# One decoder forward pass: the expert stage computed dense, with a gate matrix from one-hot matmuls, in place of gathering each token's own expert rows

## The chip, the cores and the metric

The kernel runs on one core of one Trainium2 chip. The metric is device microseconds (us) of one execution, the median over several runs; smaller is better. The core has four engines that compute, each with its own instruction stream: TensorE (PE in the profile, with its weight loads as PEld), VectorE (DVE), ScalarE (ACT) and GpSimd (POOL). SyncE (SP) issues most of the DMA transfers; GpSimd issues the gathers. The streams meet only where one waits for a semaphore that another raises.

## The reference

256 tokens of width 1024 pass through a first layer (mixer, then the expert stage), then through two more layers (a gated linear attention layer and a sparse attention layer, each with a memory attention and a feed-forward part). The change touches the expert stage alone, which is this, for two blocks of 128 tokens:

```python
N_KEYS = 128; N_EXPERTS = N_KEYS * N_KEYS; PEER_HEADS = 8; PEER_HALF = 128; PEER_TOPK = 16
q = (hb @ w_q).reshape(PEER_TOKEN_BLOCK, PEER_HEADS, 2, PEER_HALF)
s = jnp.einsum('thpc,hpkc->thpk', q, sub_keys).astype(jnp.float32)
top_s, top_i = lax.top_k(s, PEER_TOPK)
cand_s = top_s[:, :, 0, :, None] + top_s[:, :, 1, None, :]
cand_i = top_i[:, :, 0, :, None] * N_KEYS + top_i[:, :, 1, None, :]
...
fin_s, fin_pos = lax.top_k(cand_s, PEER_TOPK)
idx = jnp.take_along_axis(cand_i, fin_pos, axis=-1)
gates = jax.nn.softmax(fin_s, axis=-1)
u = expert_u[idx]
act = jax.nn.gelu(jnp.einsum('thkd,td->thk', u, hb).astype(jnp.float32), approximate=False)
wts = (gates * act).astype(hb.dtype)
return jnp.einsum('thk,thkd->td', wts, expert_v[idx])
```

Each of 256 tokens picks 16 of 16,384 experts in each of 8 heads, 128 picks in all. An expert is one row of `expert_u` and one of `expert_v`, 1024 f32 each. Each table is 64 MiB (67.1 MB).

## The kernel before

Activations lie transposed, `xT[128, 8, 256]`: feature in tile k on the partitions, the 256 tokens in the free dimension. `hT` is the same after the norm. Weights stream through a ring of four slots in SBUF (`wring`, 1 MiB per slot used here): SP issues the loads in the order of the list `STREAM`, and a load waits until the slot's former content has been used. Matmul results go to four PSUM banks in turn (`bank`, the order is the list `GROUPS`) and to a fifth region of four banks, `wide`. `begin(stage)` waits until the bank is free, `done` says it is full. All matmuls are f32.

The order of instructions on each engine is written out by hand; there is no scheduler.

The expert stage runs over 16 units u, each one head of one block of 128 tokens. For a unit, VectorE selects the experts: `select(u, step)`, 13 steps of maximum, index and replace operations on the score rows, which end in the expert numbers `idx`. GpSimd then gathers, for each of the 16 picks r, one row of the joined table `uv` (U and V side by side, 2048 f32) into each of 128 partitions (one per token): 1 MiB per gather, line 503, into a ring of 8 buffers `G`. VectorE multiplies the U half with the tokens' rows and sums them to one dot product per token (line 1388). ScalarE takes Gelu, VectorE multiplies with the gate (line 1409), ScalarE builds a diagonal matrix from the weight (line 663), and TensorE adds diagonal times V half into `wide` (line 2110, four matmuls of 512 columns for a pair of picks). Then the `G` buffer is free (`v_used`) for the next gather:

```python
for r in range(TOPK):
    n = u * TOPK + r
    if n >= NBUF:
        pool.wait_ge(v_used, n - NBUF + 1)
```

Between the pairs of picks TensorE does other work of the stage (`between`): query projections of later heads, their scores, and the memory projections of the later layers. At the start the stage takes the tokens in two halves: `wout`, the norm and the first queries for tokens 0 to 127, and only then for tokens 128 to 255 (lines 1931, 1952), so that the first gathers start early. At the end, the sums are transposed back (line 2036) and added to `xT`, and the first projections of the next layer (`gla_lr`, `gla_qk0`, line 2053) run in two halves as well. The matmul that follows, in both kernels, is `gla_gate` (line 2220 here).

Of the kernel before, what the change touches and what calls it, by code (L numbers as in the profile page):

```python
# [5 lines left out]
S = 256  # L6
D = 1024
# [4 lines left out]
NBUF = 8  # L12
DEEP = 4
PAIRS = TOPK // 2
# [12 lines left out]
STREAM = [("win", 16, 2048), ("mix", 4, 2048), ("wout", 4, 2048), ("wq", 5, 2048),  # L27
          ("memkv", 4, 2048), ("glalr", 1, 128), ("glaqk", 3, 2048), ("glamq", 1, 2048), ("glav", 2, 3072), ("glag", 3, 2048),
# [4 lines left out]
for _name, _c, _w in STREAM:  # L33
# [3 lines left out]

GROUPS = [("mean_x", 1, DVE_), ("wina", 4, ACT_), ("mean_mem", 1, DVE_), ("bias", 2, ACT_), ("poolmap", 2, ACT_), ("mix", 8, DVE_),
          ("wout", 4, DVE_), ("mean_ffn", 1, DVE_), ("wqa", 1, DVE_), ("scores_a", 1, ACT_), ("woutb", 3, DVE_),
          ("wqb", 1, ACT_), ("scores_b", 1, ACT_), ("woutc", 1, DVE_), ("wqc", 1, ACT_), ("mean_ffn1", 1, DVE_), ("scores_c", 1, ACT_),  # L40
          ("wq3", 1, ACT_), ("scores_3", 1, ACT_), ("wq4", 1, ACT_), ("wqb1", 1, ACT_), ("scores_4", 1, ACT_),
          ("wq5", 1, ACT_), ("wqc1", 1, ACT_), ("scores_5", 1, ACT_), ("wq6", 1, ACT_), ("wqa1", 1, ACT_), ("scores_6", 1, ACT_),
          ("wq7", 1, ACT_), ("scores_ab1", 1, ACT_), ("scores_7", 1, ACT_), ("scores_c1", 1, ACT_),
          ("memkv", 4, ACT_),
          ("peer_back", 2, DVE_), ("gla_lr", 1, ACT_), ("mean_mix0", 1, DVE_), ("gla_qk0", 1, ACT_),
# [17 lines left out]
for _name, _c, _w in STREAM:  # L63
    for _s in range(_c):
        if _name == "win":
            USED.append(("group", GROUP0["wina"] + _s + 1) if _s < 4 else ("win", 7 * (_s - 3)))
        elif _name == "wq":
            USED.append(("group", GROUP0[("wqb1", "wqc1", "wq5", "wq6", "wq7")[_s]] + 1))
        elif _name == "wout":
            USED.append(("group", GROUP0["woutb"] + _s + 1 if _s < 3 else GROUP0["woutc"] + 1))  # L70
        elif _name in ("wout0", "wout1", "memkv", "kvc", "nsamq", "nsagl"):
# [21 lines left out]
for _name, _w in [("g_ffn", 8), ("g_final", 8), ("norm_mix", 16), ("norm_mem", 16), ("norm_ffn", 16),  # L93
                  ("kv_norm", 8), ("final_norm", 8), ("pool_scale", 4), ("conv_w", 12), ("ffn_w", 264), ("ffn_b", 88),
                  ("b_gate", 4), ("out_norm", 2), ("cmp_b1", 2), ("cmp_b2k", 1), ("cmp_b2v", 64), ("group_w", 512),
# [36 lines left out]
def program(nc, a, out):  # L132
# [4 lines left out]
    with ctx:  # L137
# [14 lines left out]
        zero = sb("zero", [128, 512], bf16)  # L152
        eps = sb("eps", [128, 1])
        rstd = sb("rstd", [128, S])
        AW = 31900
# [2523 lines left out]
```

## Time and profile before

| | us |
|---|---|
| median of 3 runs | 1613.24 |
| lowest and highest run | 1611.41, 1617.57 |
| span of the profiled execution | 1608.7 |
| TensorE busy in that span | 1490.8 |
| VectorE busy | 944.0 |
| GpSimd busy | 597.0 |
| ScalarE busy | 412.9 |

The span is the time from the first to the last instruction in one profiled execution. That execution's own time is not stated beside its span in the profile; its nearest stand-in is the median of the runs, 4.5 us more than the span. Rows of grouped instructions give the busy time of the group and the mean duration of one. Matmuls overlap, so the mean duration of one (379 ns, say) is longer than the distance from one to the next; the distance is the length of a run of matmuls divided by their number.

### The profile page before, as it was taken

What the parts mean: (1) busy time and instruction counts of PE and PEld (TensorE: products, weight loads), DVE (VectorE), ACT (ScalarE), POOL (GpSimd) and SP (SyncE); (2) the same over time, 40 slices, a digit from 0 to 9 for tenths busy, and PEclk for the clock granted to TensorE, in tenths of its full rate; (3) what the DMA queues carried; (4) which work ended last, traced back from release to release, by engine and by line L of the source; (5) the groups of instructions that cost most, each with busy time, mean ns of one, the idle gap of its engine ahead of it and who ended that gap; (6) DMA issues with size and microseconds to landing.
All of it is one profiled execution on the core that took longest, in us unless ns stands there. A gap on an engine that the chain in (4) does not pass through costs nothing.

```text
span 1608.7 us, 22053 instructions
## 1 busy us (share of the span) xinstructions
PE 1490.8 (93%) x7680; PEld 1122.0 (70%) x7682; DVE 944.0 (59%) x2391; ACT 412.9 (26%) x1006; POOL 597.0 (37%) x525
## 2 busy tenths in 40 slices
PE   8999899989899877777799999999999999999997
PEld 7999845554445323223247788999998888899997
DVE  5652587666766776676457734555553145555554
ACT  2110223222222232222115521121123145311112
POOL 4860234334344444443333105555520000455551
PEclk9999999999999999999999999999999999999999
DMA  8464699999999999999994227444424220544431
GB/s 334 157 232 166 256 427 427 426 411 427 427 423 426 425 427 427 427 427 390 426 399 163 76 100 283 166 163 170 139 107 156 105 79 1 213 168 157 157 130 39
DMA packets 63383, 420.63 MB, mean 261 GB/s; under 512 B 7340, under 2 KB 7788, under 8 KB 16812
## 3 DMA queue, kind: packets, MB, share of 16 engines
q0 software_dynamic: 38560, 277.19, 41.5%
q1 hardware_dynamic: 24736, 142.35, 24.8%
q8 instruction: 47, 0.77, 0.2%
q14 instruction: 40, 0.33, 0.1%
HBM read 417.28 MB, written 3.45 MB: 262 GB/s over the span
## 4 chain that ended last, share of the span: by engine, by line
PE 66%; DMA 20%; issue 5%; DVE 4%; POOL 3%; ACT 2%; SPq 0%; POOLq 0%; DVEq 0%
DMA arena<-uv_dram,arena 18%; PE bank L2309 15%; PE wide L2349 9%; PE wide L2110 9%; PE bank L1841 6%; PE bank L1867 4%; PE bank L1960 2%; PE bank L1931 2%; POOL arena L503 2%; PE bank L2476 2%; PE bank L1921 2%; PE bank L2277 2%; PE bank L1818 2%; ACT arena L663 1%; PE bank L2132 1%
## 5 line engine op out<-in xcount | busy, mean ns | idle before, releaser
L2110 PE MATMUL wide<-arena 128*128 128x512 f32 x1024 | 473.0, 609 | 95.7 <-ACT arena L663 95.5
L2110 PEld LDWEIGHTS wide<-arena 128*128 128x128 f32 x1024 | 189.7, 193 | 356.5 <-issue 194.2
L1388 DVE CUSTOM_DVE_ANT_0 arena<-arena,wide 128x1024 f32<-128x1024 f32 x256 | 312.5, 1221 | 191.4 <-DMA arena<-uv_dram,arena 186.5
L503 POOL DMA_INDIRECT arena<-uv_dram,arena x256 | 259.4, 1013 | 405.3 <-PE wide L2110 287.8
L663 ACT ACTIVATE arena<-arena 128x2 f32<-128x2 f32 (+4 forms) x205 | 72.2, 354 | 532.8 <-DVE arena L1388 413.4
L1602 DVE SCALAR_TENSOR_TENSOR arena<-arena,prm 128x255 f32<-128x255 f32 (+1 forms) x152 | 126.0, 849 | 55.6 <-ACT arena L663 55.5
L2349 PE MATMUL wide<-arena,wring 128*128 128x256 f32 x704 | 158.6, 379 | 0.0
L2349 PEld LDWEIGHTS wide<-arena,wring 128*128 128x128 f32 x704 | 130.9, 190 | 16.2
L1636 DVE TENSOR_TENSOR arena<-bank,arena 128x128 f32<-128x128 f32 x266 | 73.9, 290 | 105.2 <-PE bank L2309 101.6
L514 POOL TENSOR_TENSOR arena<-arena 128x512 f32<-128x512 f32 x15 | 20.2, 1349 | 280.8 <-ACT arena L663 280.1
L663 ACT ACTIVATE arena<-bank 128x128 f32<-128x128 f32 (+8 forms) x101 | 40.4, 402 | 303.2 <-PE bank L2309 104.5
L2309 PE MATMUL bank<-arena 128*128 128x128 f32 x912 | 108.0, 275 | 0.0
L530 POOL TENSOR_TENSOR arena<-wring 128x512 f32<-128x512 f32 x38 | 48.3, 1272 | 158.0 <-PE bank L2309 153.7
L2309 PEld LDWEIGHTS bank<-arena 128*128 128x128 f32 x912 | 104.9, 192 | 0.0
L663 ACT ACTIVATE arena<-cst,arena 128x128 f32<-128x128 f32 x256 | 88.8, 394 | 41.2 <-DVE arena L1409 40.5
L1841 PE MATMUL bank<-hT,wring 128*128 128x256 f32 x384 | 84.9, 380 | 1.6 <-DVE hT L1149 1.6
L1841 PEld LDWEIGHTS bank<-hT,wring 128*128 128x128 f32 x384 | 72.3, 190 | 12.2 <-DVE hT L1149 2.4
L2309 PE MATMUL bank<-hT,wring 128*128 128x128 f32 x608 | 80.2, 275 | 0.0
L2309 PEld LDWEIGHTS bank<-hT,wring 128*128 128x128 f32 x608 | 76.9, 192 | 2.0
L663 ACT ACTIVATE arena<-arena,prm 128x256 f32<-128x256 f32 x76 | 41.5, 593 | 113.9 <-DVE arena L1636 113.9
L1818 PE MATMUL bank<-arena,wring 128*128 128x256 f32 x224 | 51.7, 391 | 7.7 <-DMA wring<-win_dram 7.7
L533 POOL TENSOR_TENSOR arena<-arena,wring 128x512 f32<-128x512 f32 x38 | 54.5, 1435 | 0.0
(288 smaller groups left out, 2118.0 us busy)
## 6 DMA issues: line engine op xcount, KB each, us to landing
wring<-ffn_dram SPq DMA_DIRECT2D x43, 1024.0 KB, 5.0
wring<-ffn_dram SPq DMA_DIRECT2D x44, 512.0 KB, 3.5
wring<-win_dram SPq DMA_DIRECT2D x15, 1024.0 KB, 5.3
wring<-wout_dram SPq DMA_DIRECT2D x12, 1024.0 KB, 4.8
wring<-wq_dram SPq DMA_DIRECT2D x5, 1024.0 KB, 7.6
wring<-mix_dram SPq DMA_DIRECT2D x4, 1024.0 KB, 5.3
arena<-uv_dram,arena POOLq DMA_INDIRECT x256, 12.0
wring<-memkv_dram SPq DMA_DIRECT2D x4, 1024.0 KB, 9.4
```

Source lines behind the costliest of these rows:

```text
L503: pool.indirect_dma_start(out=G[:, n % NBUF, :], out_offset=None, in_=a["uv"], in_offset=bass.IndirectOffsetOnAxis(ap=idx[:, u, r:r + 1], ...
L533: TT_(s2, s1, a11, ALU.subtract).then_inc(w_sums, 1)
L663: return nc.scalar.activation(o, i, func, scale=scale, **kw)
L1388: V.tensor_tensor_reduce(out=G[:, n % NBUF, 0:D], in0=G[:, n % NBUF, 0:D], in1=wide[:, 0:2, :].rearrange("p a b -> p (a b)"), scale=1.0, s ...
L1602: return V.scalar_tensor_tensor(out=fy[:, k % 2, c, sh:S], in0=src, scalar=w_, in1=fy[:, k % 2, c, sh:S], op0=ALU.mult, op1=ALU.add)
L1636: V.tensor_tensor(o, own, i, ALU.add).then_inc(joined, 1)
L1818: ins = MM(b[:, m * S:(m + 1) * S], w[:, (m * KT + k) * 128:(m * KT + k + 1) * 128], src[:, k, :], start=k == 0 and m == 0, stop=k == KT - ...
L1841: ins = MM(b[0:rows, m * S:(m + 1) * S], w[:, (m * kt + k) * width:(m * kt + k) * width + rows], src[:, k, :], start=k == 0, stop=k == kt - 1)
L1867: ins = MM(o, a_[:, q * 128:(q + 1) * 128], b_[:, q, :], start=q == 0, stop=q == 3)
L2110: ins = MM(wide[:, 2 + h, :], diag[:, n % 4, e, :], G[:, r % NBUF, D + 512 * h:D + 512 * (h + 1)], start=r % (HEADS * TOPK) == 0, stop=r % ...
L2309: ins = MM(o, a_[:, q * 128:(q + 1) * 128], b_[:, q, :], start=q == 0, stop=q == 3)
L2349: ins = MM(wide[:, m // 2, (m % 2) * S:(m % 2 + 1) * S], w[:, (16 + m) * 128:(17 + m) * 128], fh[:, k % 2, :], start=False, stop=last and ...
```

## The change

The expert stage no longer gathers. It computes every expert for every token:

- TensorE multiplies all of U with `hT`. A tile j is the 128 experts i*128 + j (i on the partitions); two tiles are a "duo", 16 matmuls of 256 columns, one ring slot of 1 MiB, one bank (`hidden_duo`). There are 64 duos. ScalarE takes Gelu of the bank (`gelus`).
- The gate of expert (i, j) for a token is a sum over its 128 picks. It is made by one matmul per token, a one-hot matrix of the i indices scaled by the gates (`pick_i`, written by GpSimd) times a one-hot matrix of the j indices (`pick_j`, written by ScalarE for the first 128 tokens and by VectorE for the second). Four tokens are a "quad", 64 quads, one bank of `wide` each. Picks are held for two quads (`HOLD = 2`).
- The gate matrix is multiplied into `wexp`, the 128 x 128 x 256 array of Gelu values that fills the arena: for the tiles already computed by `quad` on VectorE, and for the later tiles ScalarE puts the gates there first (`quad_rest`) and VectorE multiplies when the duo comes (`weigh`). `TOKENS_AT[p]` is the number of tokens whose gates exist when duo p is computed.
- TensorE then multiplies all of V with `wexp`, 8 matmuls of 256 columns per tile, accumulated over 128 tiles in `wide` (`value_rows`).
- The expert numbers and gates are turned (tokens from the partitions to the free dimension) by three transposes per block of 128 tokens, after duo 12 and duo 44 (`TURN_AT`). The 32 quads of the first block stand after duos 14 to 43, those of the second after duos 46 to 62.
- `select` has 12 steps; it is done for block 0 in one go, and for block 1 three steps per quad.
- The halving of tokens before and after the stage is gone: all of `wout`, queries and memory projections are computed on 256 tokens before the first duo.

```diff
-STREAM = [("win", 16, 2048), ("mix", 4, 2048), ("wout", 4, 2048), ("wq", 5, 2048),
-          ("memkv", 4, 2048), ("glalr", 1, 128), ("glaqk", 3, 2048), ("glamq", 1, 2048), ("glav", 2, 3072), ("glag", 3, 2048),
+STREAM = [("win", 16, 2048), ("mix", 4, 2048), ("wout", 4, 2048), ("memkv0", 2, 2048), ("wq", 7, 2048), ("memkv1", 2, 2048),
+          ("eu", DUOS, 2048), ("ev", DUOS, 2048),
+          ("glalr", 1, 128), ("glaqk", 3, 2048), ("glamq", 1, 2048), ("glav", 2, 3072), ("glag", 3, 2048),
...
+TURN_AT = (12, 44)
+QUADS_AFTER = [[] for _ in range(DUOS)]
+for _g in range(QUADS):
+    QUADS_AFTER[14 + _g * 29 // 31 if _g < QUADS // 2 else 46 + (_g - QUADS // 2) * 16 // 31].append(_g)
+TOKENS_AT = [4 * sum(len(_q) for _q in QUADS_AFTER[:_p]) for _p in range(DUOS)]
...
-            for u in range(UNITS):
-                gather(u)
...
+            pool.wait_ge(iota_in, 16)
+            for t in range(S):
+                half, q = divmod(t, 128)
+                if q == 0:
+                    pool.wait_ge(freed[ACT_], TAKEN[GROUP0[f"turn{half}"]])
+                if t % 4 == 0 and t >= 4 * HOLD:
+                    pool.wait_ge(q_full, t // 4 - HOLD + 1)
+                nc.gpsimd.tensor_scalar(pick_i[:, t % (4 * HOLD), :], iota, turned_[half][:, 0, q:q + 1],
+                                        turned_[half][:, 2, q:q + 1], ALU.is_equal, ALU.mult).then_inc(pick_i_in, 1)
...
+            def gelus(p):
+                n = TOKENS_AT[p]
+                b = full(f"eu{p}").rearrange("p (j t) -> p j t", j=2)
+                if n == 0:
+                    copy(by_tile[:, 2 * p:2 * p + 2], b.rearrange("p j (a t) -> p j a t", a=TT), func=ACT.Gelu).then_inc(freed[ACT_], 1)
+                    return
+                for t in range(TT):
+                    m = min(max(n - 128 * t, 0), 128)
+                    if m < 128:
+                        copy(wexp[:, t, 2 * p:2 * p + 2, m:128], b[:, :, 128 * t + m:128 * t + 128], func=ACT.Gelu)
+                copy(b[:, :, 0:n], b[:, :, 0:n], func=ACT.Gelu).then_inc(e_gelu, 1)
+            def quad_rest(g, p):
+                half, q = divmod(4 * g, 128)
+                act.wait_ge(q_full, g + 1)
+                b = wide[:, g % 4, :].rearrange("p (t j) -> p j t", t=4)
+                copy(wexp[:, half, 2 * p + 2:TILES, q:q + 4], b[:, 2 * p + 2:TILES, :]).then_inc(q_kept, 1)
+            def picks_j(g):
+                if g >= HOLD:
+                    act.wait_ge(q_full, g - HOLD + 1)
+                o = 4 * (g % HOLD)
+                for e in range(4):
+                    steps(copy(pick_j[:, o + e, :], iota, func=ACT.Abs, bias=turned_[0][:, 1, 4 * g + e:4 * g + e + 1]))
+                steps.join()
+                copy(pick_j[:, o:o + 4, :], pick_j[:, o:o + 4, :], func=ACT.Relu, scale=-1.0, bias=1.0).then_inc(pick_j_in, 1)
...
+            def weigh(p):
...
+                for t in range(1 if n <= 128 else 2):
+                    m = min(n - 128 * t, 128)
+                    w = wexp[:, t, 2 * p:2 * p + 2, 0:m]
+                    ins = V.tensor_tensor(w, b[:, :, 128 * t:128 * t + m], w, ALU.mult)
+                ins.then_inc(freed[DVE_], 1)
...
+            def hidden_duo(p):
+                w = slot("eu", p)
+                b = begin(f"eu{p}")
+                for e in range(2):
+                    for k in range(KT):
+                        ins = MM(b[:, e * S:(e + 1) * S], w[:, (e * KT + k) * 128:(e * KT + k + 1) * 128], hT[:, k, :],
+                                 start=k == 0, stop=k == KT - 1)
+                done(ins)
...
+            def quad(g):
+                if g >= 4:
+                    pe.wait_ge(q_done, g - 3)
+                pe.wait_ge(pick_j_in, g + 1)
+                pe.wait_ge(pick_i_in, 4 * g + 4)
...
+            for p in range(DUOS):
+                hidden_duo(p)
+                if p in TURN_AT:
+                    turn_chosen(TURN_AT.index(p))
+                for g in QUADS_AFTER[p]:
+                    quad(g)
...
+            for p in range(DUOS - 2):
+                w = slot("ev", p)
...
+                for j in (2 * p, 2 * p + 1):
+                    for m in range(KT):
+                        ins = value_rows(j, m, w)
+                ins.then_inc(ev_used, 1)
```

Smaller parts: four matmuls that wrote zeros before each feed-forward part are gone (line 2288), and `group_w` is loaded by a transfer of its own.

How TensorE's rows move. Before, in the middle of the expert stage, rows of line 2110 (diagonal times gathered V rows) wait for the diagonals (`diags`), with a query projection (line 1960) between them:

```order
L2110 MATMUL wide<-arena 128x512 [waits diags]
L2110 MATMUL wide<-arena 128x512 x3
L1960 MATMUL bank<-hT,wring 128x256 [waits w_full3,freed_by_act]
L1960 MATMUL bank<-hT,wring 128x256 x7
L2110 MATMUL wide<-arena 128x512 [waits diags]
L2110 MATMUL wide<-arena 128x512 x3
```

Now, in the first half of the U duos, a duo (line 1929) is followed by a quad (line 1949), which waits for both one-hot matrices and for a product of four quads earlier:

```order
L1929 MATMUL bank<-hT,wring 128x256 [waits freed_by_dve,w_full2]
L1929 MATMUL bank<-hT,wring 128x256 x15
L1949 MATMUL wide<-wring 128x128 [waits pick_i_in,pick_j_in,quad_done]
L1949 MATMUL wide<-wring 128x128 x3
L1929 MATMUL bank<-hT,wring 128x256 [waits freed_by_dve,w_full3]
L1929 MATMUL bank<-hT,wring 128x256 x15
```

TensorE's waits on the diagonals are gone; in their place stand waits on the weight ring and, before each quad, on GpSimd, ScalarE and VectorE.

On VectorE, around the second turn (duo 44), the rows are now these: the last select steps and gates of block 1 (lines 1306 to 1316), then products (1341 is `weigh`, 1354 is `quad`) and the one-hot matrices for pairs of quads (line 1328):

```order
L1306 COPY arena<-arena 128x8 [waits dve_steps]
L1308 TENSOR_TENSOR arena<-arena 128x128 [waits dve_steps]
L1312 TENSOR_REDUCE arena<-arena 128x8 [waits gexp_ready]
L1314 RECIPROCAL arena<-arena 128x8 [waits dve_steps]
L1316 TENSOR_TENSOR arena<-arena 128x128 [waits dve_steps]
L1341 TENSOR_TENSOR arena<-bank,arena 128x256 [waits quad_done,experts_gelu,group_full]
L1328 TENSOR_TENSOR wring<-wring 128x512 [waits quad_full,freed_by_act,iota_in]
```

VectorE's 256 dot products of line 1388 are gone, and nothing of VectorE's now stands between a table row's arrival and its use except through the gates.

## Rows read from the trace of the kernel before

**Rows 1.** The page: busy time of each engine.

```profile
PE 1490.8 (93%) x7680; PEld 1122.0 (70%) x7682; DVE 944.0 (59%) x2391; ACT 412.9 (26%) x1006; POOL 597.0 (37%) x525
```

**Rows 2.** The page: chain of work that ended last, share of the span by line.

```profile
DMA arena<-uv_dram,arena 18%; PE bank L2309 15%; PE wide L2349 9%; PE wide L2110 9%; PE bank L1841 6%; PE bank L1867 4%; PE bank L1960 2%; PE bank L1931 2%; POOL arena L503 2%; PE bank L2476 2%; PE bank L1921 2%; PE bank L2277 2%; PE bank L1818 2%; ACT arena L663 1%; PE bank L2132 1%
```

**Rows 3.** Windows: busy time of each engine, granted clock, DMA share and rate.

```profile
0.00:40.00 40.00, 32.34 (x144) 28.25 (x144) 23.44 (x35) 8.95 (x16) 19.12 (x18) 1.00 0.88 335
...
189.00:855.40 666.40, 569.69 (x1658) 283.44 (x1656) 450.11 (x1219) 182.16 (x492) 261.26 (x258) 0.99 0.99 416
855.40:1608.70 753.30, 742.61 (x4728) 670.31 (x4730) 391.81 (x927) 202.40 (x455) 247.53 (x192) 1.00 0.39 136
```

**Rows 4.** Costliest groups: busy us and mean ns of one, idle before, releaser.

```profile
L2110 PE MATMUL wide<-arena 128*128 128x512 f32 x1024 | 473.0, 609 | 95.7 <-ACT arena L663 95.5
...
L1388 DVE CUSTOM_DVE_ANT_0 arena<-arena,wide 128x1024 f32<-128x1024 f32 x256 | 312.5, 1221 | 191.4 <-DMA arena<-uv_dram,arena 186.5
...
L503 POOL DMA_INDIRECT arena<-uv_dram,arena x256 | 259.4, 1013 | 405.3 <-PE wide L2110 287.8
```

**Rows 5.** Timeline ahead of the stage, TensorE: start us, length us, instructions.

```profile
121.11 27.86 PE L1921 MATMUL bank<-arena,wring 128*128 128x256 f32 x128 [0.97 <-issue]
...
148.82 14.45 PE L1931 MATMUL bank<-arena,wring 128*128 128x128 f32 x128
```

**Rows 6.** The chain that ended last, in order of time: start us, length us.

```profile
879.11 6.91 PE bank L1841 x32
...
1190.71 10.36 PE wide L2349 x48
```

**Rows 7.** Timeline where the stage ends, TensorE: the first `gla_gate` matmuls.

```profile
855.33 1.96 PE L2220 MATMUL bank<-arena,prm 16*96 16x256 f32 x8
```

**Rows 8.** Timeline of VectorE: first and last instruction of one selection.

```profile
170.08 0.49 DVE L1328 MAX8 arena<-arena 128x8 f32<-128x128 f32 x2 [0.74 <-ACT arena L663]
...
179.70 0.17 DVE L1378 SCALAR_TENSOR_TENSOR arena<-arena 128x16 uint32<-128x16 f32 x1 [0.15 <-DVE arena L1374]
```

**Rows 9.** Groups of ScalarE by shape.

```profile
L663 ACT ACTIVATE arena<-cst,arena 128x128 f32<-128x128 f32 x256 | 88.8, 394 | 41.2 <-DVE arena L1409 40.5 <-DVE arena L1406 0.5 <-PE wide L2110 0.2
...
L663 ACT ACTIVATE arena<-bank 128x512 f32<-128x512 f32 x29 | 17.1, 592 | 91.4 <-PE bank L1841 65.4 <-PE bank L2410 11.8 <-DVE bank L1144 8.3
L663 ACT ACTIVATE arena<-bank 128x128 f32<-128x128 f32 x50 | 13.9, 278 | 167.9 <-PE bank L2309 104.5 <-PE bank L1867 63.4
...
L752 ACT ACT_TABLE_LOAD x16 | 20.5, 1283 | 0.3
```

**Rows 10.** Groups of VectorE by shape.

```profile
L1239 DVE TENSOR_TENSOR arena<-bank,arena 128x128 f32<-128x128 f32 x84 | 22.2, 283 | 26.1 <-PE bank L1867 26.0
...
L1371 DVE TENSOR_TENSOR arena<-arena 128x256 f32<-128x256 f32 x32 | 12.2, 422 | 0.1
...
L1269 DVE TENSOR_TENSOR xT<-bank,xT 128x512 f32<-128x512 f32 x8 | 5.5, 687 | 26.4 <-PE bank L2277 18.9 <-PE bank L2476 7.5
```

**Rows 11.** Groups of GpSimd by shape.

```profile
L530 POOL TENSOR_TENSOR arena<-wring 128x512 f32<-128x512 f32 x38 | 48.3, 1272 | 158.0 <-PE bank L2309 153.7 <-DMA wring<-ffn_dram 4.3
...
L620 POOL TENSOR_TENSOR arena<-arena 128x256 f32<-128x256 f32 x6 | 4.4, 728 | 0.5
```

**Rows 12.** Timeline: VectorE with two SBUF inputs beside GpSimd, and without.

```profile
83.08 1.10 DVE L1210 SCALAR_TENSOR_TENSOR arena<-arena,prm 128x256 f32<-128x256 f32 x1
84.50 0.47 DVE L1210 SCALAR_TENSOR_TENSOR arena<-arena,prm 128x256 f32<-128x256 f32 x1
```

**Rows 13.** The same stretch, GpSimd.

```profile
82.56 1.34 POOL L575 TENSOR_TENSOR arena<-wring,arena 128x512 f32<-128x512 f32 x1
85.00 1.27 POOL L570 TENSOR_TENSOR arena<-wring 128x512 f32<-128x512 f32 x1 [1.11 <-PE bank L1867]
```

**Rows 14.** The page: DMA issues, KB each, us from issue to landing.

```profile
wring<-ffn_dram SPq DMA_DIRECT2D x43, 1024.0 KB, 5.0
...
wring<-wq_dram SPq DMA_DIRECT2D x5, 1024.0 KB, 7.6
```

More of the change, by code:

```diff
@@ L1313, in join @@
[L1313 to L1321 removed]
+            add_groups("wout", xg0, P("g_ffn", 0, 8))
+            inverse("mean_ffn")
+            V.tensor_tensor(qTa[:, 0:2, :], halves(full("wqa")), rstd[:].unsqueeze(1).broadcast_to([128, 2, S]), ALU.mult)\
+                .then_inc(freed[DVE_], 1)
@@ L1450, in _ @@
[L1450 to L1462 removed]
+                        ins = V.tensor_reduce(chosen[:, t, p, 16 * h:16 * h + 16], oh[:, 16 * p:16 * p + 16], X, ALU.add)
@@ new lines, in quad @@
+            def quad(g, p):
+                half, q = divmod(4 * g, 128)
+                if TOKENS_AT[p]:
+                    dve.wait_ge(e_gelu, sum(TOKENS_AT[o] > 0 for o in range(p + 1)))
+                else:
+                    dve.wait_ge(freed[ACT_], TAKEN[GROUP0[f"eu{p}"]])
+                dve.wait_ge(q_full, g + 1)
+                dve.wait_ge(q_kept, g + 1)
+                w = wexp[:, half, 0:2 * p + 2, q:q + 4]
+                V.tensor_tensor(w, wide[:, g % 4, :].rearrange("p (t j) -> p j t", t=4)[:, 0:2 * p + 2, :], w, ALU.mult).then_inc(q_done, 1)
@@ new lines, in _ @@
+            memory(0)
+            score_rows(0)
+            memory(1)
+            query(1)
+            for h in range(2, HEADS):
+                query(h)
+                score_rows(h - 1)
+            memory(2)
+            score_rows(7)
+            memory(3)
+            def hidden_duo(p):
+                w = slot("eu", p)
+                b = begin(f"eu{p}")
+                for e in range(2):
+                    for k in range(KT):
+                        ins = MM(b[:, e * S:(e + 1) * S], w[:, (e * KT + k) * 128:(e * KT + k + 1) * 128], hT[:, k, :],
+                                 start=k == 0, stop=k == KT - 1)
+                done(ins)
@@ new lines, in _, with lead @@
+            for q in range(4):
+                for j in range(TILES - 4, TILES):
+                    for m in (2 * q, 2 * q + 1):
+                        ins = value_rows(j, m, last[j // 2 - DUOS + 2])
+                ins.then_inc(ev_sum, 1)
+            def lead(stage, tiles, rows, w):
+                b = begin(stage)
+                for m in range(tiles):
+                    for k in range(KT):
+                        if m == 0:
+                            pe.wait_ge(gained0, k + 1)
+                        ins = MM(b[0:rows, m * S:(m + 1) * S], w[:, (m * KT + k) * rows:(m * KT + k + 1) * rows], xgm[:, k, :],
+                                 start=k == 0, stop=k == KT - 1)
+                done(ins)
@@ L2123, in _ @@
-            done(ins)
+            lead("gla_qk0", 2, 128, slot("glaqk", 0))
             def gla_qk(stage, i, slot_):
```

781 lines of the change are left out of this document (280 added, 501 removed).

## The prediction

> **What bounds the kernel now.** I read the page's totals first: TensorE is busy 93% of the span, so over the whole program it looks like the bound [rows 1]. But the chain of waits puts 18% of the span on one transfer, the gather of `uv` rows, and that cannot lie outside the expert stage [rows 2]. The windows separate the two regimes. From 189.0 to 855.4 us, 666.4 us, the transfers run at a share of 0.99 and 416 GB/s; from 855.4 on the share is 0.39 and TensorE is busy 742.6 of 753.3 us [rows 3]. So the stage is bound by the gathers: 256 gathers of 1.05 MB are 268 MB, which at 416 GB/s take 645 us. The costliest groups agree: VectorE's dot products are busy 312.5 us with 191.4 us idle before them, ended mostly by the gather; TensorE's 1024 matmuls of line 2110 have 95.7 us of idle before them; and GpSimd's gathers wait 287.8 us for a buffer that TensorE frees [rows 4]. That last wait is the ring of 8 buffers being full in flight, not a slow TensorE. After 855.4 us the change touches almost nothing, so the sum is about where the first `gla_gate` matmul stands: 855.3 us now [rows 7].
>
> **The price of a matmul.** In a chain where TensorE waits for nothing, 32 matmuls of 256 columns take 6.91 us and 48 take 10.36 us, 0.216 us each [rows 6]; 128 matmuls of 256 columns take 27.86 us beside 128 of 128 columns in 14.45 us, 0.113 us each [rows 5]. The granted clock was 1.00 there and 0.99 in the stage [rows 3], the upper of its two levels, 2.4 GHz. The new kernel gives TensorE no reason to idle more, so I keep 0.216 and 0.113.
>
> **The sum, on TensorE's path.** The first row that changes is `wout`, which starts at 148.8 us [rows 5].
> - `wout` on 256 tokens at once, 64 matmuls: 13.8 us, to 162.6. `wqa` and the folded mean, 18 matmuls, 3.9 us, and about 0.6 us for the last addition, square and fold, to 167.1.
> - Four memory and seven query stages of 16 matmuls: 176 x 0.216 = 38.0 us. Eight score stages of 4 at 0.113: 3.6 us. To 208.7. These were spread between the gathers before; now they are on the path and fully paid.
> - U: 64 duos x 16 x 0.216 = 221.2 us. Quads: 256 x 0.113 = 28.9 us. Transposes: 6 x 0.113 = 0.7 us. V: 1024 x 0.216 = 221.2 us. Together 472.0, to 680.7.
> - After the last V matmul: VectorE's addition of 512 columns, 0.69 us [rows 10], a semaphore, two gains of about 0.4, then the rest of `gla_lr` 0.4, the mean 8 x 0.216 = 1.7 and `gla_qk0` 16 x 0.216 = 3.5: 7.4 us. GpSimd's final squares (one product and three additions of 128x512 behind the last sum, 1.27 us each [rows 11], after a product that ends near 2.3) are done at about 6.5 us, just covered.
>
> Without any stall `gla_gate` starts at 688.1.
>
> **What must stay hidden.** The weights: 1.05 MB per duo of 3.46 us is 303 GB/s. One such load lands in 5.0 to 7.6 us [rows 14], and a slot has three duos, 10.4 us, to be refilled. The start of the program drew 335 GB/s from the same SP queue while TensorE ran [rows 3]. I cost this at nothing; without that cover see the third rival.
>
> The first selection: one unit goes from 170.1 to 179.9 us, 9.8 [rows 8]; without the last step and the negated maximum it is 9.2 us, eight units 73.6. It starts when the norm is finished, about 173.3, and ends at 247; the gates need an exponential, a table load (1.28 us [rows 9]), four more steps (3.6 us, somewhat over a third of a unit) and three small operations, 252.5. Duo 12 ends at 208.7 + 13 x 3.46 = 253.6. Cost nothing, but the margin is 1 us; each 1% on selection is 0.7 us, and a unit at 10.2 us would cost 7.
>
> First half, duos 14 to 43, one quad each in 30 duos (two have a second): a period of 3.46 + 0.48 = 3.94 us. ScalarE is fullest. The ScalarE rows give 278 ns for 128 columns and 592 for 512 from PSUM, and 347 ns per member of a pair with a pointer (88.8 / 256) [rows 9]. Gelu in three pieces is about 0.9 us, `picks_j` 4 x 0.31 + 0.1 + 0.6 = 2.0, `quad_rest` 0.4: 3.5 per duo. With 394 ns for each of the four it is 3.9. Cost nothing, at most 3 us in all. VectorE: 96 steps are 73.6 us, products 283 ns at 128 columns and 687 at 512 [rows 10], so 32 quads at 0.40 and 29 weighings at 0.30 are 21.5: 95 of 122 us, hidden.
>
> At the second turn the cover is missing. VectorE reaches the gates of block 1 2.1 us after duo 43 ends; subtraction 0.6, table load and exponential 1.6, sum and product 1.1 bring it to 5.5, and TensorE arrives at 3.9 (quad, duo 44). Cost 1.7 us, bounds 0 and 4.
>
> Second half, duos 46 to 62, 32 quads: nearly all duos have two, a period of 3.46 + 0.91 = 4.37 us. Only two quads of picks are held, so the picks of the second quad after the next duo are made inside that period. VectorE's chain after a duo ends: Gelu 1.1, weighing 0.65, then twice product 0.55 and one-hot 0.64 to 0.69 (422 ns at 256 columns with two SBUF inputs, 687 at 512 [rows 10]), about 4.3 us; allowed are 4.37 + 0.46 = 4.83. GpSimd must write eight 128x128 one-hots in this time, an operation that no row shows. Nearest: 728 ns for 128x256 and 1272 for 128x512 with two inputs [rows 11]; the line through these gives 0.46 us at 128 columns, the upper bound with growth by size; with one input I see no row, and the fixed part of that line alone, 0.18, is the lower bound. I take 0.37, nearer the upper end because the only rows are two-input ones. It also collides with VectorE: a VectorE operation with two SBUF inputs took 1.10 us while a GpSimd operation of 1.34 ran and 0.47 when it had ended [rows 12, 13]. VectorE's one-hots have two SBUF inputs, so they and GpSimd's exclude each other for 2 x 0.69 = 1.4 us per duo. GpSimd: 0.5 + 8 x 0.37 + 1.4 = 4.9, 0.03 over the 4.83; VectorE with a wait behind GpSimd for each one-hot, 5.0 to 5.1, 0.25 over. Times 16 duos with pairs: 4 to 5 us; I take 5, bounds 0 and (at 0.46, GpSimd 5.6) 12.
>
> The Trainium skill has the rule behind this collision, SBUF — State Buffer, "Who interferes with whom": a VectorE instruction with two SBUF inputs and a GpSimd instruction that reads SBUF hold a shared port in turn, whole instructions long. By that rule the trace agrees, with 1.10 against 0.47. It speaks against placing these one-hots on two engines at once; by its opposite the second half would cost nothing. The same skill, GPSIMD Engine Reference, "4.1 Engine selection", says that GpSimd is roughly at line rate with one input, and slower with two. No run here shows it yet; an estimate from its 1.2 GHz is 0.11 us plus dispatch, and the sum would be up to 5 us smaller.
>
> Sum: 688.1 + 1.7 + 5 + 0.5 for small waits = 695.3. The change saves 855.3 - 695.3 = 160.0, so the span becomes 1608.7 - 160.0 = 1448.7. The four zero matmuls ahead of each feed-forward part I cost at nothing: TensorE waits there for the next gains anyway; bound 1.7 us of gain. The runs' median was 4.5 us above the span; with that, **1453 us**.
>
> **The rivals.**
> 1. *The one-hots become the bound.* If a 128x128 one-hot on GpSimd costs as much as the 128x256 row, 0.73, then in the second half 0.5 + 5.8 + 1.4 = 7.7 us against 4.83, 2.9 us x 16 = 46 us in place of 5: 1494. For it: two pointer scalars and two operations, never seen here. Against: one input, half the columns. ScalarE going from 3.5 to 4.5 in the first half would add 17, 1470. Chance 0.20, times 1465 to 1510.
> 2. *Selection is late* at the first turn: with the collision-free rows 9.2 us it is not; at 10.2 it costs 7 and gives 1460. This lies in the range of the forecast.
> 3. *The other side: the loads don't overlap.* If a load starts to move only when the one ahead has landed, a duo takes 5.3 us (between 5.0 and 7.6 [rows 14]). Then 128 x 5.3 = 678 us stand in place of 472, and the time is about 1453 + 206 = 1659, slower. It decides from 4.94 us per load on (472 + 160 = 632 over 128). For it: 1 MB in 5.0 us is 210 GB/s. Against: 335 GB/s in the first window. Chance 0.03.
> 4. *No stall at all*: 1453 - 7 = 1446, with the zero matmuls on the path 1444. This lies at the lower end of the forecast's range.
>
> **How the numbers follow.** The forecast case, TensorE bound with 0 to 15 us of stalls, has a chance of 0.77 and its own range 1444 to 1465. The one-hot case reaches on to 1510; I cut at 1488, which leaves out about 0.07 of it, 0.03 for the loads and 0.04 below 1443 and for what I don't see. A difference of 0.5%, 8 us, is what a measurement of this kernel can tell from none. All cases but the loads save over 100 us: faster 0.96, same 0.01, slower 0.03.
>
> **What would show it.** Right: `gla_gate` starts between 688 and 710 us in the new span; 16 matmuls of a duo take 3.46 us; the V part takes 221 us with no gap; the transfers run near 300 GB/s and not 416. The second turn shows a gap of 1 to 3 us, the second half gaps of some tenths before every second quad, ended by VectorE or GpSimd. Wrong: gaps before the first quad of each pair (one-hots are the bound), a wait of TensorE on weights (loads), a gap at duo 12 (selection), or matmuls further apart than 0.216 us. The prediction falls if GpSimd's one-hot takes over 0.6 us, or if the strided writes into `wexp` (16 bytes in every 512), which no row shows either, cost VectorE and ScalarE more than their column counts say; doubled they would add up to 20 us.

## The result: slower, and the profile after

The changed kernel takes 1984.68 us (median of 4 runs, 1979.03 to 1988.88) against 1615.40 of the kernel before (4 runs on the same chip, 1611.41 to 1619.97): a ratio of 1.228, with a 95% interval from 1.224 to 1.232. The forecast was 1453 with a range from 1444 to 1488, so it was wrong in sign and by 532 us. Two of the four runs took 1979.03 and 1980.68 us at a mean granted clock of 0.999 and 0.998, the other two 1988.67 and 1988.88 us at 0.994; the profile is of the run of 1988.67 us, and its span is 1986.7 us.

The page of the changed kernel, busy time of each engine, which answers to [rows 1]:

```profile
PE 1964.0 (99%) x10928; PEld 1757.9 (88%) x10928; DVE 693.5 (35%) x1834; ACT 373.8 (19%) x918; POOL 558.4 (28%) x524
```

TensorE is busy 1964 of 1987 us, 473 us more than before. VectorE is busy 250 us less. In the chain of waits all transfers together are down to 1%; against [rows 2] it is TensorE nearly from end to end (by engine, then by line):

```profile
PE 96%; DVE 2%; DMA 1%; POOL 1%; SPq 0%; issue 0%; ACT 0%; DVEq 0%; POOLq 0%
PE bank L1929 22%; PE wide L1962 22%; PE bank L2183 12%; PE bank L1778 8%; PE wide L2223 8%; PE bank L1804 4%; PE wide L1949 3%; PE bank L2350 1%; PE bank L1859 1%; PE bank L2153 1%; PE bank L1868 1%; PE bank L1755 1%; PE wide L2296 1%; DMA arena<-invcnt_dram 1%; PE wide L2329 1%; PE bank L2024 1%
```

Windows of the changed kernel, cut at its stages (columns as in [rows 3]; up to `wout`, up to the first duo, the U part, the V part, the rest):

```profile
0.00:148.80 148.80, 138.28 (x947) 128.42 (x948) 80.96 (x168) 22.25 (x45) 79.93 (x66) 1.00 0.60 219
148.80:267.70 118.90, 118.90 (x583) 105.52 (x583) 70.29 (x278) 14.21 (x31) 3.80 (x3) 1.00 0.38 133
267.70:767.60 499.90, 499.90 (x2568) 446.90 (x2567) 136.61 (x445) 128.57 (x375) 218.50 (x256) 1.00 0.39 135
767.60:1209.64 442.04, 442.04 (x2049) 388.85 (x2049) 7.22 (x11) 4.59 (x8) 3.29 (x3) 1.00 0.42 148
1209.64:1986.70 777.06, 764.90 (x4786) 688.16 (x4786) 398.42 (x933) 204.16 (x459) 252.90 (x196) 0.98 0.40 136
```

From 148.8 to 1209.6 us TensorE has no idle time and the upper clock, while the transfers move 133 to 148 GB/s instead of 416. So the gathers' bound is gone, as forecast, and TensorE's own work is the bound, as forecast. Only this work is twice as long as forecast: the first duo starts at 267.7 where 208.7 stood in the sum, and V takes 442.0 us where 221.2 stood. The costliest groups say why, against [rows 4]:

```profile
L1929 PE MATMUL bank<-hT,wring 128*128 128x256 f32 x2048 | 450.3, 379 | 0.0
L1962 PE MATMUL wide<-arena,wring 128*128 128x256 f32 x2048 | 442.2, 379 | 0.0
...
L598 POOL TENSOR_SCALAR wring<-wring 128x128 f32<-128x128 f32 x256 | 218.5, 866 | 352.9 <-ACT wring L646 199.0
```

The program issues 64 duos of 16 matmuls at line 1929, which is 1024, and 1024 at line 1962. The profile counts 2048 for each. **Each f32 matmul of the program is two TensorE records.** (The f32 transposes are one record each: six for the six of `turn_chosen`.) The chain of waits, in order of time (start, length), shows it at `wout` (line 1868), at a single duo and in the V part:

```profile
149.22 27.63 PE bank L1868 x128
...
373.45 6.91 PE bank L1929 x32
...
767.60 442.04 PE wide L1962 x2048
```

`wout` is 64 matmuls, counted at 13.8 us: the record counts are 128 and 27.63 us. A duo is 16, counted at 3.46 us: 32 records and 6.91 us. The spacing of records is the 0.216 us of the prediction; a 256-column f32 matmul of the program costs 0.432 us.

### The profile page after: what moved, and what is told of

It reads as the page before. It is cut to its first block, busy times and chain, and to the rows that moved or that the text cites. A ratio compares the mean times of both kernels' runs of the same rounds, so it can differ in the third digit from the quotient of the medians.

```text
span 1986.7 us, 27415 instructions
## 1 busy us (share of the span) xinstructions
PE 1964.0 (99%) x10928; PEld 1757.9 (88%) x10928; DVE 693.5 (35%) x1834; ACT 373.8 (19%) x918; POOL 558.4 (28%) x524
## 4 chain that ended last, share of the span: by engine, by line
PE 96%; DVE 2%; DMA 1%; POOL 1%; SPq 0%; issue 0%; ACT 0%; DVEq 0%; POOLq 0%
PE bank L1929 22%; PE wide L1962 22%; PE bank L2183 12%; PE bank L1778 8%; PE wide L2223 8%; PE bank L1804 4%; PE wide L1949 3%; PE bank L2350 1%; PE bank L1859 1%; PE bank L2153 1%; PE bank L1868 1%; PE bank L1755 1%; PE wide L2296 1%; DMA arena<-invcnt_dram 1%; PE wide L2329 1%; PE bank L2024 1%
## 5 line engine op out<-in xcount | busy, mean ns | idle before, releaser
L1929 PE MATMUL bank<-hT,wring 128*128 128x256 f32 x2048 | 450.3, 379 | 0.0
L1962 PE MATMUL wide<-arena,wring 128*128 128x256 f32 x2048 | 442.2, 379 | 0.0
L1962 PEld LDWEIGHTS wide<-arena,wring 128*128 128x128 f32 x2048 | 389.1, 190 | 52.9
L1929 PEld LDWEIGHTS bank<-hT,wring 128*128 128x128 f32 x2048 | 385.4, 190 | 50.4
L598 POOL TENSOR_SCALAR wring<-wring 128x128 f32<-128x128 f32 x256 | 218.5, 866 | 352.9 <-ACT wring L646 199.0
L646 ACT ACTIVATE arena<-bank 128x128 f32<-128x128 f32 (+21 forms) x196 | 70.3, 379 | 671.7 <-PE bank L1929 344.4
L2223 PE MATMUL wide<-arena,wring 128*128 128x256 f32 x704 | 158.6, 379 | 0.0
L2223 PEld LDWEIGHTS wide<-arena,wring 128*128 128x128 f32 x704 | 130.9, 190 | 16.2
L1778 PE MATMUL bank<-hT,wring 128*128 128x256 f32 x608 | 134.3, 380 | 2.9 <-DVE hT L1110 2.9
L603 POOL TENSOR_TENSOR arena<-xT 128x512 f32<-128x512 f32 x4 | 4.3, 1082 | 456.1 <-DVE xT L1394 456.1
L1778 PEld LDWEIGHTS bank<-hT,wring 128*128 128x128 f32 x608 | 114.5, 190 | 19.1 <-DVE hT L1110 3.7
L1341 DVE TENSOR_TENSOR arena<-bank,arena 128x256 f32<-128x256 f32 (+15 forms) x66 | 20.7, 335 | 255.0 <-PE bank L1929 137.3
L2183 PEld LDWEIGHTS bank<-hT,wring 128*128 128x128 f32 x608 | 76.9, 192 | 2.0
```

Of the source, the lines that this page charges most:

```text
L598: nc.gpsimd.tensor_scalar(pick_i[:, t % (4 * HOLD), :], iota, turned_[half][:, 0, q:q + 1], turned_[half][:, 2, q:q + 1], ALU.is_equal, AL ...
L646: return nc.scalar.activation(o, i, func, scale=scale, **kw)
L1778: ins = MM(b[0:rows, m * S:(m + 1) * S], w[:, (m * kt + k) * width:(m * kt + k) * width + rows], src[:, k, :], start=k == 0, stop=k == kt - 1)
L1929: ins = MM(b[:, e * S:(e + 1) * S], w[:, (e * KT + k) * 128:(e * KT + k + 1) * 128], hT[:, k, :], start=k == 0, stop=k == KT - 1)
L1962: return MM(wide[:, m // 2, (m % 2) * S:(m % 2 + 1) * S].rearrange("p (a t) -> p a t", a=TT), w[:, o:o + 128], by_tile[:, j], start=j == 0 ...
L2183: ins = MM(o, a_[:, q * 128:(q + 1) * 128], b_[:, q, :], start=q == 0, stop=q == 3)
```

## The experiments

Theory A: the matmuls cost twice the forecast, and nothing else limits the stage. The rivals: something around the matmuls, such as the weights' transfers, takes the other half of the time, or the producers of the one-hot matrices ("one-hots" below) hold TensorE up. The kernels that use bf16 read the upper 16 bits of the same f32 words in place, so the transfers stay as they are and the values multiplied have fewer digits. Each text on what was expected was on record before its run.

**e1_v_half.** The V matmuls of odd tiles are left out.

```diff
-                for j in (2 * p, 2 * p + 1):
+                for j in (2 * p,):
...
-                for j in range(TILES - 4, TILES):
+                for j in range(TILES - 4, TILES, 2):
```

> Leaves out the V matmuls of every odd tile (512 of 1024); all loads and waits stay. Theory A (an f32 matmul of the program is two TensorE records of 0.216 us, so 0.432 us each): V falls from 442 to 221 us and the time from 1985 to about 1764 us. Rival B (a V matmul costs the forecast 0.216 us and the other half of the 442 us is something around them, such as the ring's refills): the time falls by about 110 us, to 1874 us. If refills bound V, it stays near 1985.

1761.59 us in one run, span 1759.7. The group of the V part:

```profile
L1962 PE MATMUL wide<-arena,wring 128*128 128x256 f32 x1024 | 221.2, 379 | 0.0
```

The 512 matmuls of the program that are left are 1024 records and 221.2 us, 0.432 us each. The run is 223 us shorter; 512 matmuls at the double price are 221. Theory A holds.

**e2_v_noload.** The V loads move 16 of 2048 columns.

```diff
-                    sp.dma_start(wring[:, (n0 + s) % RING, 0:width], a[name][slot]).then_inc(w_full[(n0 + s) % RING], 16)
+                    cols = 16 if name == "ev" else width
+                    sp.dma_start(wring[:, (n0 + s) % RING, 0:cols], a[name][slot][:, 0:cols]).then_inc(w_full[(n0 + s) % RING], 16)
```

> The V loads carry 16 of 2048 columns, so the matmuls multiply what lies in the ring; this leaves V's values out. Theory A: nothing waits for the loads and nothing collides with them, so the time stays at 1985 us within 10, and the V records stay 0.216 us apart. Rival B (transfers into the ring slow the matmuls that read it): V shrinks towards 221 us and the time towards 1764 us.

1988.95 us, span 1987.1. The window of the V part:

```profile
767.60:1209.60 442.00, 442.00 (x2049) 389.91 (x2049) 7.22 (x11) 4.59 (x8) 3.28 (x3) 1.00 0.02 4
```

The transfers run at 4 GB/s instead of 148, and V takes the same 442.0 us. They have no part in its length.

**e3_v_bf16.** The V product in bf16, two matmuls of 128 columns for each of 256.

```diff
+        def hi(v):
+            return v.bitcast(bf16).rearrange("p (n two) -> p n two", two=2)[:, :, 1]
...
-                return MM(wide[:, m // 2, (m % 2) * S:(m % 2 + 1) * S].rearrange("p (a t) -> p a t", a=TT), w[:, o:o + 128],
-                          by_tile[:, j], start=j == 0 and m % 2 == 0, stop=j == TILES - 1 and m % 2 == 1)
+                for a_ in range(TT):
+                    n_ = (m % 2) * S + 128 * a_
+                    ins = MM(wide[:, m // 2, n_:n_ + 128], hi(w[:, o:o + 128]), hi(wexp[:, a_, j, :]),
+                             start=j == 0 and m % 2 == 0 and a_ == 0, stop=j == TILES - 1 and m % 2 == 1 and a_ == TT - 1)
+                return ins
```

> The V product alone in bf16, on the upper 16 bits of V and of the weights as they lie in memory (values are cut, nothing is converted), as two matmuls of 128 columns each. Theory A: the two records per f32 matmul are passes that the data type asks for; bf16 shows one record per matmul and V falls to 115 us (0.056 each) at the least, 231 us at the most (0.113, the length of an f32 record of 128 columns); with the loads at 5 us and three in flight near 175 us, so about 1718 us. Rival (TensorE is held by weight loads of 0.19 us): 2048 x 0.19 = 389 us, 1932 us.

1705.32 us, span 1703.3. The group of the V part:

```profile
L1968 PE MATMUL wide<-arena,wring 128*128 128x128 bf16 x2048 | 126.7, 218 | 35.4 <-DMA wring<-ev_dram 35.4
```

The window over it:

```profile
767.70:934.00 166.30, 129.51 (x2061) 117.62 (x2059) 6.69 (x10) 4.59 (x8) 3.28 (x3) 1.00 0.97 397
```

2048 matmuls of the program are 2048 records here: in bf16 a matmul is one record. It is also cheap, 126.7 / 2048 = 0.062 us for 128 columns, where two records of 0.113 make 0.226 in f32 [rows 5]. Now the transfers are the bound, at a share of 0.97: the V part takes 166 us, of which TensorE waits 35.4 for `ev`.

The recorded rival, weight loads of 0.19 us as TensorE's limit, asked for 389 us, and V took 166. That alone doesn't settle it for f32, since the weight loads are shorter in bf16 as well (97 ns). The trace of the kernel before does: the 128-column f32 records of line 1931 stand 0.113 us apart [rows 5], though the weight load of each lasts 192 ns, so the loads overlap. This is their row (shortest, median and longest in ns, start of the first and the last):

```profile
L1931 PEld LDWEIGHTS bank<-arena,wring x256: 190/192/193, 148.6 to 186.9; 128*128 128x128 f32 x128
```

**e4_uv_bf16.** The U product in bf16 as well.

```diff
-                        ins = MM(b[:, e * S:(e + 1) * S], w[:, (e * KT + k) * 128:(e * KT + k + 1) * 128], hT[:, k, :],
+                        ins = MM(b[:, e * S:(e + 1) * S], hi(w[:, (e * KT + k) * 128:(e * KT + k + 1) * 128]), hi(hT[:, k, :]),
```

> U and V products in bf16 on the upper 16 bits of tables, tokens and weights (values are cut). Theory A: a duo costs 16 x 0.108 = 1.7 us, under its load. Then the forecast's rival of the one-hots comes true: GpSimd's one-hot took 0.866 us, 64 quads x 4 x 0.866 = 222 us plus the wait for q_full, about 240 us for the quads after 40 us of duos and the wait for the first selection; V 115 to 231 us. gla_gate at about 267 + 300 + 175 = 742 us in place of 1220, the time about 1510 us (range 1440 to 1600), faster than the kernel before. Rival (with 0.37 us per one-hot as forecast): about 1420 us. If the data type does not change the price: 1985 us.

1467.29 us (4 runs, 1461.87 to 1474.83), ratio to before 0.910 (0.905 to 0.915), span 1461.7, inside the expected range. The chain of waits now runs through GpSimd's one-hots (line 602) for 204 us, here in order of time:

```profile
302.81 100.88 POOL wring L602 x125
411.33 103.64 POOL wring L602 x120
```

TensorE's waits for them (us in total, times, longest):

```profile
PE wide L1953 <- POOL wring L602: 42.0, 49, 2.4
```

Their group:

```profile
L602 POOL TENSOR_SCALAR wring<-wring 128x128 f32<-128x128 f32 x256 | 213.9, 849 | 126.9 <-ACT wring L650 126.9
```

The four one-hots of a quad take 3.4 us, longer than duo and quad together (1.8 to 2.0 and 0.9 us). This is the first rival of the prediction; it becomes visible once the duos are short.

**e5_one_op.** e4 with only the comparison in GpSimd's one-hots.

```diff
                 nc.gpsimd.tensor_scalar(pick_i[:, t % (4 * HOLD), :], iota, turned_[half][:, 0, q:q + 1],
-                                        turned_[half][:, 2, q:q + 1], ALU.is_equal, ALU.mult).then_inc(pick_i_in, 1)
+                                        None, ALU.is_equal).then_inc(pick_i_in, 1)
```

> The bf16 version of U and V, with GpSimd's one-hot as one operation (is_equal alone), which leaves the gates out. If the second operation with its pointer is what the instruction costs, the 0.85 us fall to about 0.5 and the two chains of one-hots (100.9 and 103.6 us) to about 75 and 65 us, where ScalarE and VectorE take over: 1467 falls to about 1400. If the price is per instruction or per element of the first operation, 0.85 and 1467 stay.

1415.42 us in one run, span 1413.6. The group of the one-hots:

```profile
L602 POOL TENSOR_SCALAR wring<-wring 128x128 f32<-128x128 f32 x256 | 163.3, 656 | 134.0 <-ACT wring L650 128.6 <-PE wide L1953 4.8
```

TensorE's wait for them:

```profile
PE wide L1953 <- POOL wring L602: 22.1, 20, 1.4
```

One operation with one pointer takes 656 ns, the second operation with its pointer adds 193; about 500 had been expected for the first. With GpSimd busy 51 us less on them the span is 48 us shorter, so the one-hots did bound e4.

**e6_split.** e4 with the one-hots shared: GpSimd makes those of 3 of 4 tokens in the first block and of 2 in the second, VectorE the others.

```diff
+POOLS = lambda g: 3 if g < QUADS // 2 else 2
...
+                if t % 4 >= POOLS(t // 4):
+                    continue
...
+            def picks_i(g):
+                half, q = divmod(4 * g, 128)
+                for e in range(POOLS(g), 4):
+                    V.tensor_scalar(pick_i[:, (4 * g + e) % (4 * HOLD), :], iota, turned_[half][:, 0, q + e:q + e + 1],
+                                    turned_[half][:, 2, q + e:q + e + 1], ALU.is_equal, ALU.mult).then_inc(pick_i_dve, 1)
```

> The bf16 version, with the i one-hots shared: GpSimd makes three of the four tokens of a quad in the first block and two in the second, VectorE the rest (tensor_scalar of 128x128). Theory (one-hots of GpSimd bound the U stage now): the first chain is then set by ScalarE at about 3.0 us per quad, 96 us in place of 101, the second falls from 104 to 75 us, where VectorE is full; the time is about 1430 us (1415 to 1445). Rival (VectorE's one-hots wait behind GpSimd's at the shared port): nothing is gained or up to 20 us is lost, 1467 to 1490.

**1406.92 us** (4 runs, 1401.71 to 1411.08), ratio to before 0.871 (0.866 to 0.875), span 1402.5: the fastest version measured, 13% below the kernel before, and 8 us below the range that was expected. The groups of the one-hots on GpSimd and on VectorE:

```profile
L605 POOL TENSOR_SCALAR wring<-wring 128x128 f32<-128x128 f32 x160 | 140.6, 890 | 140.3 <-ACT wring L653 129.8 <-PE wide L1972 10.2
...
L1367 DVE TENSOR_SCALAR wring<-wring 128x128 f32<-128x128 f32 x96 | 31.6, 356 | 0.2 <-ACT wring L653 0.2
```

TensorE's waits:

```profile
PE wide L1987 <- DMA wring<-ev_dram: 35.6, 60, 3.1
...
PE bank L1960 <- DVE arena L1323: 2.8, 2, 2.0
PE wide L1972 <- POOL wring L605: 2.8, 6, 0.6
```

The window over the U part:

```profile
267.70:466.40 198.70, 183.34 (x1550) 158.16 (x1549) 157.50 (x546) 122.62 (x375) 140.59 (x160) 0.99 0.88 336
```

VectorE makes the same one-hot in 356 ns, 0.40 of GpSimd's 890. The recorded rival, VectorE's one-hots waiting behind GpSimd's, is not what shows: the longest of the 96 takes 467 ns. The wait on GpSimd falls from 42.0 to 2.8 us, and the U part from 257 to 199 us. What remains in V is the transfers. In U no single bound is left: TensorE is busy 183 of 199 us and waits 6.7 us for `eu`, but the chain of waits over this part passes through TensorE for only 49%, and through the `eu` transfers for 13% and GpSimd's one-hots for 12%.

**e8_split21.** e6 with GpSimd's share cut to 2 and 1 of 4.

```diff
-POOLS = lambda g: 3 if g < QUADS // 2 else 2
+POOLS = lambda g: 2 if g < QUADS // 2 else 1
```

> As the version with shared one-hots, but GpSimd makes two of four tokens in the first block and one in the second. If VectorE has room in the first block (79% busy) this is equal or up to 5 us better than the other sharing; if VectorE is full, its select steps push the second turn back and it is 5 to 20 us slower, 1435 to 1450 us.

1414.96 us (4 runs, 1411.12 to 1419.52), ratio to before 0.876 (0.872 to 0.881). TensorE now waits on VectorE's one-hots:

```profile
PE wide L1972 <- DVE wring L1367: 9.9, 21, 1.6
```

This is more than the 2.8 us that e6 waits on GpSimd. The medians lie 8 us apart, inside the 5 to 20 that were expected if VectorE is full, though both times are lower than expected. The intervals of the two ratios overlap: that e6 is the better share is likely and not shown.

**e7_before_bf16.** The kernel before, with diagonal times V rows in bf16.

```diff
-                            ins = MM(wide[:, 2 + h, :], diag[:, n % 4, e, :], G[:, r % NBUF, D + 512 * h:D + 512 * (h + 1)],
+                            ins = MM(wide[:, 2 + h, :], hi(diag[:, n % 4, e, :]), hi(G[:, r % NBUF, D + 512 * h:D + 512 * (h + 1)]),
```

> The kernel before, with the product of diagonal and gathered V row in bf16 on the upper 16 bits (values are cut). TensorE's busy time on this line falls from 473 to about 120 us. If the gathers bound the stage, as the prediction read it, the time stays within 1% of 1613 us; what is gained at most is the time from the last gather to the sum, a few us. If TensorE was the bound there as well, it falls by 50 us or more.

1612.50 us (10 runs, 1608.44 to 1618.94), ratio 0.999 (0.997 to 1.002): no change. The window of the stage and of the rest, against [rows 3]:

```profile
189.00:855.00 666.00, 336.93 (x1126) 174.07 (x1146) 451.45 (x1221) 181.54 (x492) 261.67 (x258) 0.64 0.99 416
855.00:1609.00 754.00, 742.97 (x4731) 670.49 (x4732) 392.18 (x927) 202.49 (x456) 247.62 (x192) 1.00 0.40 136
```

TensorE's busy time in the stage falls from 570 to 337 us, and the stage stays 666 us long at 416 GB/s. The gathers were its bound, as the prediction read it. The row of the line that was changed, against the first of [rows 4]:

```profile
L2114 PE MATMUL wide<-arena 128*128 128x512 bf16 x492 | 205.0, 555 | 328.4 <-ACT arena L667 327.1 <-issue 0.7
```

The program's 512 matmuls show as 492 records here (their weight loads as 512), where they were 1024 in f32. They are busy 205 us and not the expected 120: the granted clock of the stage was 0.64 on average. So bf16 in the arithmetic alone brings the kernel before nothing, and what e6 gains needs the dense stage and bf16 together. Tables that lie in memory as bf16 would halve the bytes of the gathers and of the dense stage alike; no run tries that, and it is the rival that stays open for the choice between the two stages.

## Why the prediction was wrong

**The step that failed is "The price of a matmul".** It says "32 matmuls of 256 columns take 6.91 us ... 0.216 us each", and 0.113 for 128 columns. The times and counts of [rows 5, 6] were read rightly, but the counts are of records. The 32 rows are the 16 matmuls of one stage, the 128 rows of line 1921 are 64 matmuls, and [rows 4] give 1024 for line 2110, whose loops issue 256 picks times two halves, 512. Any of these, held against the code, would have given 0.432 and 0.226. The prediction multiplied a price per record by a number of matmuls of the program, so every matmul term of its sum came out at half of what it costs (all but the 0.7 us of the six transposes):

| | forecast | with the right price | measured |
|---|---|---|---|
| first duo starts | 208.7 | 268.0 | 267.7 |
| U part, without stalls | 250.8 | 501.6 | 499.9 |
| V part | 221.2 | 442.4 | 442.0 |
| `gla_gate` starts | 695.3 | 1232.2, 1225.0 without stalls | 1224.1 |
| span | 1448.7 | | 1986.7 |

The second column doubles 59.3 us ahead of the first duo, 472.0 in it and behind it, and 5.6 of the 7.4 at the end (the mean, `gla_qk0` and the rest of `gla_lr`): 536.9 us more. `gla_gate` at 695.3 + 536.9 = 1232.2, less the 7.2 us of stalls that did not come, is 1225.0. The last 9.2 us of the 538 between 1448.7 and 1986.7 lie behind `gla_gate`, where the two kernels hold nearly the same work (762.6 us against 753.4); the clock accounts for them, see the last section.

With the right price the same working gives 1983 to 1990 us, so no other step has to be wrong to explain the miss. The other terms that were mis-sized, the one-hot above all, did not show because the longer duos cover them; that is luck and not a right price. The dense stage puts 942 us of TensorE in the place of 645 us of gathers.

**Point by point.**
- *"The new kernel gives TensorE no reason to idle more"*: right. From 148.8 to 1209.6 no wait is on record. "TensorE bound with 0 to 15 us of stalls" is what happened, at the wrong price.
- *The weights, 303 GB/s needed, cost nothing*: right in its result; since a duo takes 6.91 us only 148 GB/s are drawn. A load lands in 4.8 us. That loads overlap was seen in e3, where 397 GB/s moved against 210 for one load after the other. The third rival had the right sign by the wrong mechanism; e2 excludes it.
- *The first selection, margin 1 us*: never late in the changed kernel, where duo 12 ends 45 us later against the first duo than in the sum. It was priced too high: with no wait of VectorE between them the units follow each other every 8.1 us (the same row starts at 237.63 and 245.73), not 9.2. With the short duos of e6 both turns together (line 1960) wait 2.8 us for VectorE.
- *The second turn, 1.7 us; the second half, 5 us*: neither came. A period there is 6.91 + 1.8 = 8.7 us, and the slowest producer needs 7.1. The timeline of the changed kernel in the second half, GpSimd and TensorE:

```profile
639.98 7.12 POOL L598 TENSOR_SCALAR wring<-wring 128x128 f32<-128x128 f32 x8 [1.58 <-PE wide L1949]
...
640.61 7.07 PE L1929 MATMUL bank<-hT,wring 128*128 128x256 f32 x32
640.80 0.68 DVE L1328 TENSOR_TENSOR wring<-wring 128x512 f32<-128x512 f32 x1
```

- *GpSimd's one-hot, 0.37 us with bounds 0.18 and 0.46*: wrong, 866 ns on average, above even the 0.73 of the first rival. The prediction had no row of this operation and drew a line through two shapes of another one; it named "takes over 0.6 us" as a thing that would bring it down. It did not show, since the duos that cover it are twice as long as well. With duos of 3.46 us it would have been the bound: eight one-hots of 0.87 us are 6.9 us against the 4.83 allowed.
- *VectorE and GpSimd exclude each other*: right, but the price was too high, and it is mostly GpSimd that pays. Alone, a GpSimd one-hot takes 0.79 us. One that starts inside VectorE's 512-column product (two SBUF inputs, 0.68 us) takes 0.88 us (late in it) to 1.32 us (early in it): in 19 of 20 cases it ends 0.67 us after the product does, wherever it started; in the one that is left, with 1.87 us, a second product follows at once. Those that start up to 0.13 us ahead of the product are held up as well, to 1.30 to 1.32 us. VectorE loses little: its product takes 0.76 to 0.84 us in the four cases in which a one-hot has started 0.15 to 0.23 us ahead, 0.67 to 0.72 in all others. Single instructions of the changed kernel show the three cases: GpSimd behind VectorE, GpSimd alone, VectorE behind GpSimd.

```profile
624.47 0.68 DVE L1328 TENSOR_TENSOR wring<-wring 128x512 f32<-128x512 f32 x1
624.66 1.15 POOL L598 TENSOR_SCALAR wring<-wring 128x128 f32<-128x128 f32 x1
...
626.58 0.79 POOL L598 TENSOR_SCALAR wring<-wring 128x128 f32<-128x128 f32 x1
...
719.00 0.80 POOL L598 TENSOR_SCALAR wring<-wring 128x128 f32<-128x128 f32 x1
...
719.15 0.84 DVE L1328 TENSOR_TENSOR wring<-wring 128x512 f32<-128x512 f32 x1
```

  Eight one-hots of 0.79 are 6.3 us and took 7.1, so the collision costs GpSimd 0.8 us per duo, where the prediction had 1.4. The Trainium skill, SBUF — State Buffer, "Who interferes with whom", calls the shared port an exclusive lock, and says that the loser waits for the whole instruction. On GpSimd's side the trace agrees; on VectorE's it does not: in those cases VectorE's product is held up until 0.31 us after the start of a one-hot of 0.79, not until its end.
- *The strided writes into `wexp`*: no extra cost shows on VectorE. Its product of 392 columns into `wexp` took 0.57 us (line 1354, at 640.32), and the line through 283 ns at 128 columns and 687 at 512 [rows 10] gives 0.56.

The Trainium skill has a reason for the price. FP8 and Floating Point Precision, "TensorE Precision Notes", says that true f32 takes four passes through the array, for the products of high and low parts. The trace agrees: 0.432 us for 256 columns in f32 against 1.81 us for 16 such matmuls in bf16 (e6, at the upper clock), 0.113 us each, a factor of 3.8. How four passes become two records, no run here shows. The prediction took the price from rows alone, and the rows were right only per record.

## What to carry to other kernels

Before a duration per instruction is multiplied, hold the count of its group against the loops that issue it; here one f32 matmul is two records of TensorE, and any group of f32 matmuls in the trace before would have told so. A dense product in place of a gather trades transfer time for TensorE time: here it loses in f32 (942 us of TensorE for 645 us of gathers) and wins with products in bf16 (365 us for both parts in e6), where transfers at 400 GB/s and the one-hots are the next bounds. An operation that no row shows is not bounded by rows of another kind: put it where an error of a factor of two is covered, or on the engine whose rows are known. And where two engines may share something, look at the durations of both: the mean of VectorE's product (697 ns) hid what the single one-hots of GpSimd show.

## What the runs showed of the hardware that was not expected

- An f32 matmul is two records, a bf16 matmul one: 2048 records for 1024 matmuls, against 2048 for 2048. The two f32 records of a matmul take 3.8 times one of bf16.
- A 128x128 comparison and product with two pointers takes GpSimd 0.79 us alone and 849 to 925 ns on average beside VectorE's work, and VectorE 356 ns; with the comparison alone GpSimd takes 656 on average.
- A GpSimd one-hot that starts inside a VectorE product with two SBUF inputs ends 0.67 us after it. In the changed kernel 54 of the 256 one-hots took over 0.81 us, 19 us in all above 0.79 each; there this was covered by the duos.
- In e7 TensorE, idle half of the stage (337 of 666 us busy), was granted 0.64 on average where it had 0.99 [rows 3]; with f32 it had been busy 570. What bf16 saved there went in part to the lower of the two levels, 1.2 GHz, at no cost since the gathers bound. In e4, with waits of up to 2.4 us between short duos, 16 bf16 matmuls took 3.42 us at one place (461.71) and 1.98 at the next (467.83); the mean clock of the U part was 0.94. In e6, whose U part is 59 us shorter and has fewer waits, it was 0.99.
- In the profiled execution of the changed kernel the clock fell to the lower level for about 20 us far behind the stage, though TensorE was busy without a gap before and in it. Windows of the changed kernel:

```profile
1580.00:1600.00 20.00, 20.00 (x107) 17.75 (x106) 8.03 (x22) 5.93 (x13) 2.51 (x4) 0.87 0.76 247
1600.00:1610.00 10.00, 10.00 (x48) 10.00 (x49) 0.00 (x0) 0.00 (x0) 0.00 (x0) 0.50 0.01 2
1610.00:1620.00 10.00, 10.00 (x39) 8.55 (x39) 1.02 (x5) 2.20 (x5) 0.00 (x0) 0.75 0.00 0
```

These three windows hold about 20 us at half the rate, from which an estimate of the time lost is 10 us. It fits the length from `gla_gate` to the end, 762.6 us here against 754.9 in e6 and 753.4 before, both at a mean clock of 1.00 there. What makes the clock fall stays open.
